# First output products of a state-space stage ahead of its last chunk matrices, with the weight split and low parts on other engines

### What does this kernel compute?

```
def s5_mixer(h, a_re, a_im, log_step, b_re, b_im, c_re, c_im, d, w_out):
    """h (B, L, D). Per group g: state_t = Abar_g state_{t-1} + Bbar_g u_t (64 complex),
    y = Re(C_g state_t) + D u_t, then GELU and a GLU output projection."""
...
    y = jax.nn.gelu(y).astype(h.dtype)
    val, gate = jnp.split(y @ w_out, 2, axis=-1)
    return val * jax.nn.sigmoid(gate)
```

### What does the change do?

The low part Gl is no longer a subtraction on VectorE. PE multiplies Gh by a negated identity (`nid`, made once by ScalarE) and accumulates into bank 7 (`s5_low` on PE, L634), and ScalarE copies the bank (`s5_gl`). PE's loop puts the increments behind the state outputs, and the back transposes between the two transposes. The first output product is written out in pieces (`ssm_first`, one group k each), and the loop's last chunk matrices, back transposes and low part stand between these pieces. The low halves of weight pair 0 are made by GpSimd, and ScalarE's two copies for them stand apart (`split_first`). Of a table that GpSimd made, VectorE makes the imaginary half. U_s has four buffers in place of three, and tiles are placed in another order.

```
@@ -626,11 +626,48 @@
+            def s5_low(t):
+                pe.wait_ge(s5_s["gh"], t + 1)
...
+                mm(PS[:, 7, :], nid[:, :], Gh[:, t, :], start=False, stop=True, skip_group_check=True).then_inc(s5_s["lm"], 1)
...
+            def ssm_first(k):
+                pe.wait_ge(s5_s["gl"], k + 1)
+                for m in range(4):
+                    c0 = (k // 4) * HALF + (k % 4) * 512 + m * P
+                    o = PS[:, m, :]
+                    mm(o, Wh[:, 0, c0:c0 + P], Gl[:, k, :], start=k == 0, stop=False)
+                    mm(o, Wl[:, 0, c0:c0 + P], Gh[:, k, :], start=False, stop=False)
+                    last = mm(o, Wh[:, 0, c0:c0 + P], Gh[:, k, :], start=False, stop=k == KT - 1)
+                    if k == KT - 1:
+                        last.then_inc(acc_ready, 1)
             for t in range(KT):
                 b = t % 2
                 pe.wait_ge(s5_s["xin"], t + 1)
-                if t + 1 < KT:
-                    s5_increments(t + 1)
...
                 last.then_inc(s5_s["ie"], 1)
                 if t + 1 < KT:
+                    s5_increments(t + 1)
+                if t:
+                    s5_low(t - 1)
+                if t + 1 < KT:
                     s5_lags(t + 1)
...
+                    s5_chunks(t)
+                    if t + 2 < KT:
+                        s5_transposes(t + 2, 0)
+                    s5_back(t)
+                    if t + 2 < KT:
+                        s5_transposes(t + 2, 1)
+
+            pe.wait_ge(s5_s["kc"], KT)
+            pe.wait_ge(split_l, 1)
+            for k in range(4):
+                ssm_first(k)
+            s5_chunks(KT - 1)
+            pe.wait_ge(split_l, 2)
+            ssm_first(4)
+            s5_back(KT - 1)
+            ssm_first(5)
+            s5_low(KT - 1)
+            ssm_first(6)
+            ssm_first(7)
@@ -782,9 +821,8 @@
-            for j in range(3):
-                product(P_SSM + j, j % 2, KT, 4, Gh, Gl, by_k=j == 0,
-                        ready=(lambda k: pe.wait_ge(s5_s["gl"], k + 1)) if j == 0 else None)
+            for j in range(1, 3):
+                product(P_SSM + j, j % 2, KT, 4, Gh, Gl)
@@ -1337,11 +1377,20 @@
+            def s5_gl(t):
+                act.wait_ge(s5_s["lm"], t + 1)
+                nc.scalar.copy(Gl[:, t, :], PS[:, 7, :]).then_inc(s5_s["gl"], 1)
+
+            def split_first(h):
+                act.wait_ge(raw_in[h], 16 * 3)
+                nc.scalar.copy(w_high(0, h, HALF), raw[:, h, :]).then_inc(split_h, 1)
@@ -1350,21 +1399,24 @@
             for t in range(KT):
-                if t:
-                    s5_gelu(t - 1)
                 if t + 2 < KT:
                     s5_uu(t + 2)
+                if t:
+                    s5_gl(t - 1)
                 if t == KT - 2:
-                    split(0, half_width(0))
+                    split_first(0)
                 if t + 1 < KT:
                     s5_k(t + 1)
                 s5_yi(t)
                 if t + 2 < KT:
                     s5_ft(t + 2, 0)
+                if t == KT - 2:
+                    split_first(1)
+                s5_gelu(t)
+                if t + 2 < KT:
                     s5_ft(t + 2, 1)
                     s5_bb(t + 2)
-            s5_gelu(KT - 1)
+            s5_gl(KT - 1)
@@ -1911,15 +1965,10 @@
-                if t:
-                    s5_low(t - 1)
-                if t == KT - 1:
-                    low(0, half_width(0))
+                if t + 3 < KT:
+                    s5_uu(t + 3)
                 if t + 1 < KT:
                     s5_states(t + 1)
-                if t + 3 < KT:
-                    s5_uu(t + 3)
-            s5_low(KT - 1)
@@ -2610,6 +2662,9 @@
+            for h in range(2):
+                pool.wait_ge(split_h, h + 1)
+                TTg(w_low(0, h, HALF), raw[:, h, :], w_high(0, h, HALF).bitcast(F32), ALU.subtract).then_inc(split_l, 1)
             pool.wait_ge(s5_s["gl"], KT)
             pool.wait_ge(s5_s["y"], KT)
```

More of the change, by code:

```diff
@@ L617, in s5_increments @@
                             last = mm(PS[64 * e:64 * e + 64, 4, c * 256 + i * 64:c * 256 + i * 64 + 64],
[L618 removed]
+                                      FT[:, c, i, 64 * e:64 * e + 64], U_s[:, t % 4, 4 * e + i, :], start=True, stop=True)
                 last.then_inc(s5_s["inc"], 1)
@@ L1298, in _ @@
             nc.scalar.copy(RHO[:, :, 1:], prm[:, 12, :].rearrange("p (i o) -> p i o", o=1).broadcast_to([P, 32, NC_S5 - 1])).then_inc(rho_done, 1)
+            act.wait_ge(cst_in, 16)
+            nc.scalar.mul(nid[:, :], ident, -1.0).then_inc(s5_s["nid"], 1)
             act.wait_ge(ada_pe, N_ADA_PE)
@@ L1808, in _ @@
             double(4, 0, 16)
+            dve.wait_ge(s5_s["pw"], 1)
+            qa = [PS[:, 6, 0:224].rearrange("p (j i) -> p j i", j=7), ct[:, 0:224].rearrange("p (j i) -> p j i", j=7)]
+            for x in range(2):
+                q0 = QP[:, 1 - x, 0, :].rearrange("p (o i) -> p o i", o=1).broadcast_to([P, 7, 32])
+                step(TT(qa[x], AP_[:, x, 1:8, :], q0, ALU.mult))
+            sync()
+            TT(QP[:, 1, 1:8, :], qa[0], qa[1], ALU.add).then_inc(s5_s["tabi"], 1)
             dve.wait_ge(nm_r0, 1)
```

72 lines of the change are left out of this document (36 added, 36 removed).

### Where does the old version spend its time?

How to read it: one execution, slowest core, us unless ns; L and a number is a source line. 1 busy time by engine, 2 the same in 40 slices (tenths; PEclk the granted TensorE clock), 3 DMA queues, 4 the chain that set the end, 5 groups by cost and what they waited for, 6 DMA issues and landing times.

```text
span 2649.5 us, 37249 instructions
## 1 busy us (share of the span) xinstructions
PE 2595.6 (98%) x15424; PEld 2204.6 (83%) x15424; DVE 1460.3 (55%) x2165; ACT 1057.2 (40%) x1558; POOL 112.1 (4%) x146
## 2 busy tenths in 40 slices
PE   6899999999999999999999999999999999999998
PEld 3789888888898888888888888988889988988887
DVE  8877555565563333465555555844336777834335
ACT  4635222233242222255555555523223565522323
POOL 7610000000000000000000000000000000000000
PEclk8999999999999999999999999999999999999999
DMA  7574555422322222222222222122222122222220
GB/s 259 84 288 166 191 191 191 183 72 96 112 96 97 98 101 103 96 72 72 83 73 77 79 72 96 65 104 95 95 96 80 65 80 96 85 106 96 96 95 32
DMA packets 55204, 287.04 MB, mean 108 GB/s; under 512 B 7009, under 2 KB 17505, under 8 KB 29058
## 3 DMA queue, kind: packets, MB, share of 16 engines
q1 hardware_dynamic: 49106, 242.21, 27.0%
q0 software_dynamic: 5936, 42.51, 4.4%
HBM read 278.41 MB, written 2.10 MB: 106 GB/s over the span
## 4 chain that ended last, share of the span: by engine, by line
PE 89%; DVE 5%; ACT 3%; DMA 1%; issue 1%; SPq 1%; DVEq 0%; ACTq 0%
PE PS L684 18%; PE PS L686 18%; PE PS L685 18%; PE PS L819 4%; PE PS L821 4%; PE PS L820 4%; PE PS L777 1%; PE PS L776 1%; PE PS L775 1%; PE PS L848 1%; PE PS L850 1%; PE PS L849 1%; PE PS L904 1%; PE PS L710 1%; PE PS L711 1%
## 5 line engine op out<-in xcount | busy, mean ns | idle before, releaser
L684 PE MATMUL PS<-Hl,Wh 128*128 128x512 f32 x1256 | 489.0, 389 | 0.8 <-DVE Wl L1683 0.7
L686 PE MATMUL PS<-Hh,Wh 128*128 128x512 f32 x1256 | 488.6, 389 | 0.0
L685 PE MATMUL PS<-Hh,Wl 128*128 128x512 f32 x1256 | 488.6, 389 | 0.0
L1215 ACT CAST Wh<-raw 128x2048 fp32r<-128x2048 f32 (+2 forms) x156 | 281.1, 1847 | 400.6 <-PE PS L686 380.7
L1683 DVE TENSOR_TENSOR Wl<-raw,Wh 128x2048 fp32r<-128x2048 f32 (+2 forms) x160 | 347.0, 2208 | 66.7 <-ACT Wh L1215 66.4
L684 PE MATMUL PS<-Gl,Wh 128*128 128x512 f32 x880 | 343.3, 390 | 0.0
L686 PE MATMUL PS<-Gh,Wh 128*128 128x512 f32 x880 | 343.0, 390 | 0.0
L685 PE MATMUL PS<-Gh,Wl 128*128 128x512 f32 x880 | 343.0, 390 | 0.0
L684 PEld LDWEIGHTS PS<-Hl,Wh 128*128 128x128 f32 x1256 | 235.7, 188 | 50.2 <-DVE Wl L1683 1.4
L686 PEld LDWEIGHTS PS<-Hh,Wh 128*128 128x128 f32 x1256 | 235.7, 188 | 49.1
L685 PEld LDWEIGHTS PS<-Hh,Wl 128*128 128x128 f32 x1256 | 235.8, 188 | 48.8
(11 more groups left out here) (473 smaller groups left out, 4691.9 us busy)
## 6 DMA issues: line engine op xcount, KB each, us to landing
raw<-wstream SPq DMA_DIRECT2D x152, 1024.0 KB, 6.2
raw<-wstream SPq DMA_DIRECT2D x64, 768.0 KB, 4.4
adab<-adaw POOLq DMA_DIRECT2D x40, 1024.0 KB, 6.1
raw<-wstream SPq DMA_DIRECT2D x20, 512.0 KB, 4.1
raw<-adap SPq DMA_DIRECT2D x4, 1024.0 KB, 11.2
ada_land<-adap SPq DMA_DIRECT2D x4, 1024.0 KB, 19.0
MT<-KPX SPq DMA_DIRECT2D x64, 64.0 KB, 2.9
X<-xT SPq DMA_DIRECT2D x1, 2048.0 KB, 8.2
```

The costliest lines, as they stand in the source:

```text
L684: mm(o, Wh[:, s, c0:c0 + P], xl[:, k, :], start=k == 0, stop=False)
L685: mm(o, Wl[:, s, c0:c0 + P], xh[:, k, :], start=False, stop=False)
L686: last = mm(o, Wh[:, s, c0:c0 + P], xh[:, k, :], start=False, stop=k == kt - 1)
L1215: nc.scalar.copy(w_high(p, h, widths[h]), raw[:, h, 0:widths[h]]).then_inc(split_h, 1)
```

### How fast was the old version?

| | before |
|---|---|
| median of 3 runs | 2655.51 us (2651.01 to 2655.68) |
| the profiled execution | 2651.29 us |
| its span, first to last instruction | 2649.5 us |
| mean granted clock of PE | 0.992 |
| TensorE busy | 2595.6 us, 98% |
| VectorE busy | 1460.3 us, 55% |
| ScalarE busy | 1057.2 us, 40% |
| GpSimd busy | 112.1 us, 4% |

### Faster or slower?

Run time stayed within half a per cent, up by 0.43%.

The changed kernel takes **2663.19 us** (median of 5 runs, 2661.41 to 2666.81) against 2655.51 us of the kernel before (5 runs, 2650.48 to 2655.94). The ratio is **1.0043, with a 95% interval of 1.0032 to 1.0055**: slower, and by more than the 0.2% that can be told from no change. (The quotient of the two medians is only 1.0029: the five readings of the kernel before fall in two groups, 2650.5 to 2651.0 and 2655.5 to 2655.9, while its median over the 14 to 27 readings taken beside the experiments is 2651.7 to 2652.7.) The profiled executions took 2664.11 and 2651.29 us, spans of 2662.3 and 2649.5: 12.8 us apart.

What follows compares the result with a forecast made beforehand. TensorE's nearly gapless products bound the kernel, with VectorE's equally long chain meeting them at the norm's sums; 8.2 us lateness there plus 4.3 us slow clock, 12.5 on 2653.4, gave 2666 us, range 2655 to 2673.

Steps and rivals of the forecast that it cites:

- What bounds the kernel: TensorE, busy 98% of the span, and VectorE's adaptive-weight chain of 80.3 us arrive together at the norm's sums, 212.32 us.
- The loop, costed at nothing: Loop over groups: no gain or loss, last state of the stage still at 118.74 us; at most 4.2 us given back.
- the ring of copy and transfers: In the loop: lag copy, eight DMA issues and landing allow one group per 9 to 9.8 us, untouched by the change.
- G: End of the stage's last low part Gl, which the loads wait for: forecast 141.1 us against 132.03, 9.1 us later.
- The start of the products: First output product behind the loop's last state products: forecast to start at 121.6 us, filling the old gap.
- The chain behind G: VectorE's adaptive-weight steps from the last low part to the norm's sums: 80.3 less 0.7 and 0.2, so 79.4 us.
- TensorE's lead: TensorE 6.3 us ahead from product 1 on, reaching the norm's sums near 206, then standing still nearly 15 us.
- The clock: Behind the new standstill at the norm's sums, granted clock near 0.5 for 8 to 9 us, costing 4.3 us.
- The sum: Whole kernel: 8.2 us late at the norm's sums plus 4.3 us of clock, 12.5 us, giving 2666 us.
- Faster: PE's lead survives: Rival at the norm's sums: nearly all 17.2 us of adab waits go, 6.3 us carries to the end, 2647 us; 7%.
- no change: Rival: quick loop gives back 4.2 us and full clock returns at once, 2657 us, within 0.2%; 13%.
- slower, but more: Rival: clock drops early, around 115 to 121 us, up to 4.3 us more, 2670 us; within the 80% for slower.

Runs made afterwards that it cites:

- experiment 10: The kernel before with four buffers instead of two for the first twelve gate-weight loads; 2650.51 us, ratio 0.9996.
- experiment 1: The changed kernel with the last group's chunk matrices, back transposes and low part ahead of all output products again; 2654.75 us, ratio 1.0009.
- experiment 3: The kernel before with GpSimd's loads of the second adaptive weights held until the first accumulator of output product 0 is done; 2665.96 us, ratio 1.0049.
- experiment 7: The changed kernel with short tail and early loads, GpSimd also making one half of the next weight split; 2651.86 us, ratio 1.0000.
- experiment 5: The changed kernel with four unused matmuls in TensorE's wait for the loop's first chunk matrices; 2664.9 us, ratio 1.0048.
- experiment 9: The changed kernel with four buffers instead of two for the first twelve gate-weight loads, orders kept; 2653.03 us, ratio 1.0004.
- experiment 4: The changed kernel with 48 unused matmuls keeping TensorE busy in its wait ahead of the norm's sums; 2662.78 us, ratio 1.0044.
- experiment 11: The changed kernel with short tail, early loads and four gate-weight buffers; 2646.29 us, ratio 0.9978.
- experiment 12: As experiment 11, plus the gate's input loaded ahead of the third and fourth gate weights and four unused matmuls at the loop's start; 2645.64 us, ratio 0.9977.
- short tail: Order edit to the changed kernel: one block of products ahead of the last chunk matrices, half blocks in two waits for ScalarE; alone 2654.58 us.
- early loads: Edit: the first two gate-weight loads wait only for the last chunk matrices, the gate's input for the copies back; with short tail 2651.86 us.
- experiment 6: The changed kernel with only the short tail; 2654.58 us, ratio 1.0007.
- experiment 8: As experiment 7, plus the four unused matmuls of experiment 5 at the loop's start; 2653.05 us, ratio 1.0004.
- experiment 2: The changed kernel with GpSimd's second adaptive-weight loads waiting for the copies back, no longer for the last low part; 2661.58 us, ratio 1.0035.

### Why was the prediction right, and which terms were off?

**What bounds the kernel: right.** The step that decided the case was to read TensorE's one wait of 0.47 us and VectorE's table of waits together: two chains that end at the same point, one of which the change delays. (Strictly, TensorE's own stream was the later one: VectorE waited 0.7 us for its last square, and experiment 10 frees VectorE's chain without effect.) Experiments 1 and 3 show it from both sides: the order behind the loop alone takes the loss away, and late loads alone make it in a kernel without the change.

**The loop, costed at nothing: 2.3 us off in the profiled execution, for the clock at its start.** I let the last state stand at 118.74; it came at 121.04. The prediction had no term for the loop's start. There TensorE waited 3.57 us for the first chunk matrices (1.11 in the profiled run of before) and ran at the lower clock behind it, so that the third copy of lags came 2.9 us later (72.43 to 69.51). Like for like, the loop is not slower. Where the changed loop kept its clock (the profiled run of experiment 7) the eighth copy came at 115.70 and the last state ended at 118.29; where the loop of before lost some of its own (experiment 10) they stood at 118.46 and 120.65. First chunk matrices and eighth copy of these two:

```profile
59.92 1.09 PE L640 MATMUL PS<-MT,U_s 128*64 128x128 f32 x16 [2.94 <-DMA MT<-KPX]
...
115.70 1.00 ACT L1359 COPY KPX<-PS 16x1024 f32<-16x1024 f32 x1
```

```profile
59.99 1.09 PE L663 MATMUL PS<-MT,U_s 128*64 128x128 f32 x16 [2.83 <-DMA MT<-KPX]
...
118.46 1.00 ACT L1332 COPY KPX<-PS 16x1024 f32<-16x1024 f32 x1 [0.35 <-PE PS L620]
```

The step that failed was to take the ring of copy and transfers as the loop's pace in every turn. From the third copy on the loop was quicker than the ring that I thought fixed, 45.8 us for the next five copies where it had been 47.0, and most of these copies waited for TensorE's lags (L606): four of the five before, three after, and in each kernel one for a transfer. Experiment 5 bears out the cold start as the cause at the third group, but not that its removal brings the end forward: there the transfers did hold the loop, and 0.7 us was left at G.

**The start of the products:** 123.39 for a forecast of 121.6; the 1.8 us are the loop's. GpSimd's split took 4.55 us a half (9.09 for both), for an estimate of 5.1; it began at 118.42 and not by 116, so its first half was done only 0.4 us ahead of the first product. The products then ran without a gap at 0.227 us, as costed.

**G: +11.3 us for a forecast of +9.1.** Of the 2.2 us too little, 1.8 are the start of the products. The order between the first product and G was costed to within 0.4 us (19.9 us for 19.5).

**The chain behind G:** 80.5 us for a forecast of 79.4. I took off 0.7 and 0.2 us for waits that ought to vanish. They did vanish, but the waits for loads took their place, 18.6 us for 17.2. That loads into two buffers lengthen the chain is shown by experiment 9, which cuts it to 69.7 with the start where it was. The Trainium skill (Perfetto Trace Analysis, Optimization Strategy) says that the same gap coming back on the engine that should be saturated can mean too few buffers. The six waits for loads here were such gaps, and the two more buffers bear the rule out, though on an engine that was busy for 55% of the span only.

**TensorE's lead, no term of the sum: 1.6 us for a forecast of 6.3.** It came to the sums at 210.22 (223.78 less 13.56) and not near 206; before, it came at 211.85. Product 1 started at 149.82 for a forecast of 147.6, as G was later by as much. From there to the sums it took 60.4 us, 58.0 before: 1.6 of the 2.4 us are two further waits for the low parts of weights (0.63 us ahead of L723, 0.99 ahead of L814) that had no place in the forecast. So the stall is 13.56 us and not nearly 15.

**The clock: 1.6 us for a forecast of 4.3.** The row behind the 4.3 us gap of before was the wrong measure for a stall of 13.6 us. Experiment 4 isolates it: 13.89 us from the sums to those of the second half with TensorE kept busy, 15.46 without. The granted clock behind the stall was 0.79 for 8.3 us, where I expected about 0.5 for 8 to 9.

**The sum** was +12.5 us, 2666 us in all, for a measured 2663.19. It came out at +12.8 between the profiled executions (the ratio makes it 11.4), because two errors of size stand against each other: 3.3 us too little at the sums (1.8 for the start of the products, 0.4 for the order, 1.1 for the chain), 2.7 too much at the clock. The direction and the mechanism are shown; the match of the size to 0.3 us is not to the forecast's credit.

**The rivals.** "Faster: PE's lead survives" had the right condition: it needed nearly all of the waits for the gate loads to go. In the change as made they stayed, 18.6 us. In experiments 11 and 12, with four buffers, the short tail and the early loads, VectorE's table of waits has no load left, and the lead survives, at 2646 us for the 2647 that the rival gave; but with a lead of 1.6 us the change as made could not have got there. The rule that says to improve the engine with the highest occupancy first, with TensorE's headroom judged by its floating-point rate and its share of weight loads (the Trainium skill, Perfetto Trace Analysis, Identifying the Most-Contended Engine), read as in the prediction, would have had the change pay; the trace of after disagrees, with TensorE's matmuls busy for 98% and its weight loads for 83% of both spans and 13.56 us lost at one wait. Rival "no change" fell with the measurement. Of "slower, but more" nothing is seen: the granted clock is 1.00 from 100 to 143.3 us.

### What carries over to other kernels?

Before long work is put ahead of short work, ask what hangs on the short work: here 2.5 us of matmuls and four passes of ScalarE held the issue of loads that paced the next 80 us. Where the busiest engine's waits are all but gone, look for the side chain that ends at the same place, before filling the busy engine's gaps. An earlier start of the chain (experiment 6) and a third and fourth buffer (experiment 9) each took the loss back, some 10 us, and neither was faster than the kernel before. Only with both (and the early loads), in experiments 11 and 12, did the work done ahead turn into time: 2646 us, 0.2% under the kernel before.

### What did the runs show of the hardware?

- **A stall's length did not set what the clock cost behind it.** From the first half's sums to the second half's (L543 to L552) is 13.89 us at full clock (before, experiments 1 and 4). Behind waits of 3.99, 6.06, 6.62, 8.14, 11.97, 12.45, 12.94 and 13.56 us (experiments 9, 7, 8, 6, 5, 3, 2 and the changed kernel) it was longer by 1.5, 2.1, 2.7, 2.1, 1.7, 2.5, 2.4 and 1.6 us, with TensorE busy throughout at a mean granted clock of 0.82 to 0.89; behind 0.98 us, by nothing.
- **Whether the clock falls at the loop's start differs between profiled runs with the same loop, before the change and after it.** In three runs with before's loop (before, experiments 10 and 3) the waits for the first chunk matrices were 1.11, 2.83 and 3.13 us; the granted clock from 60 to 64 us was 1.00, 0.69 and 0.53, and the eighth copy of lags came at 116.54, 118.46 and 120.79. In the changed loop a wait of 2.94 us (experiment 7) left the clock at 1.00, and behind waits of 3.22 to 4.11 us it was 0.50 in the 4 us from the chunk matrices on. So times in and behind the loop stood 2 to 4 us apart between profiled runs whose loop is the same, and distances from G on compare better between runs than the times themselves. Each kernel was profiled once, so how often its loop starts cold is not known.
- **GpSimd's subtraction of 128x2048 took 4.55 us, VectorE's 2.25** (4.49 for two halves) in the changed kernel.
